# Who transposes the feed-forward inputs: SyncE's DMA for six tiles of nine, TensorE for three, with two output sums moved up

**Trace summary.** How to read it: one execution, slowest core, us unless ns; L and a number is a source line. 1 busy time by engine, 2 the same in 40 slices (tenths; PEclk the granted TensorE clock), 3 DMA queues, 4 the chain that set the end, 5 groups by cost and what they waited for, 6 DMA issues and landing times.

```text
span 1817.1 us, 26424 instructions; the slowest of 8 cores (1811.2 to 1817.1 us)
## 1 busy us (share of the span) xinstructions
PE 1766.8 (97%) x9845; PEld 941.5 (52%) x9940; DVE 786.9 (43%) x1215; ACT 505.7 (28%) x935; POOL 134.2 (7%) x139
## 2 busy tenths in 40 slices
PE   5999999999999999999999999999999999999997
PEld 3465545544544556555555556565656565644443
DVE  6655525825523511242415150515051505158886
ACT  5645335645621410000000000000000000007787
POOL 1001221222000000000000000000000000000000
PEclk9999999999999999999999999999999999999999
DMA  9951497276564272534334352534344342567432
GB/s 255 233 142 36 155 216 140 37 145 96 173 160 66 41 127 47 85 55 72 69 63 77 54 86 47 87 53 76 64 68 72 60 81 48 95 116 142 97 86 93
DMA packets 66772, 177.91 MB, mean 98 GB/s; under 512 B 27476, under 2 KB 28884, under 8 KB 62808
## 3 DMA queue, kind: packets, MB, share of 16 engines
q0 software_dynamic: 28960, 108.60, 36.6%
q1 hardware_dynamic: 37400, 67.10, 11.7%
q10 hardware_dynamic: 288, 0.52, 0.1%
HBM read 259.90 MB, written 18.87 MB: 153 GB/s over the span
## 4 chain that ended last, share of the span: by engine, by line
PE 92%; DMA 2%; DVE 2%; issue 1%; ACT 1%; SPq 0%; DVEq 0%; ACTq 0%; POOLq 0%
PE pf L282 89%; DMA arena<-xp 2%; PE pf L287 1%; DMA arena<-w_k 1%; DVE arena L1836 1%; PE pf L462 0%; PE pf L390 0%; PE pf L450 0%; SPq L2424 0%; PE pf L520 0%; PE pf L342 0%; DVE arena L1707 0%; PE pf L483 0%; DVE arena L1914 0%; PE pf L484 0%
## 5 line engine op out<-in xcount | busy, mean ns | idle before, releaser
L282 PE MATMUL pf<-arena 128*128 128x512 bf16 (+2 forms) x8809 | 1690.8, 353 | 14.1 <-DVE arena L1796 4.0
L282 PEld LDWEIGHTS pf<-arena 128*128 128x128 bf16 x8904 | 866.6, 98 | 812.2 <-issue 26.9
L1826 DVE TENSOR_TENSOR arena<-pf,arena 128x384 bf16<-128x384 f32 x132 | 73.6, 558 | 606.9 <-PE pf L282 606.9
L1126 ACT ACTIVATE arena<-pf 128x384 bf16<-128x384 f32 x132 | 64.8, 491 | 894.4 <-PE pf L282 894.4
L1836 DVE TENSOR_TENSOR arena<-pf,arena 128x512 f32<-128x512 f32 x396 | 271.6, 691 | 64.4 <-DVE arena L1836 51.6
L2293 POOL DMA_DIRECT2D arena<-w_f x44 | 31.0, 704 | 677.0 <-PE pf L282 648.0
L287 PE MATMUL pf<-arena 128*128 128x128 bf16 x556 | 42.4, 230 | 20.2 <-DVE arena L1484 9.8
L287 PEld LDWEIGHTS pf<-arena 128*128 128x128 bf16 x556 | 36.9, 103 | 29.3 <-issue 23.8
L1484 DVE SCALAR_TENSOR_TENSOR arena<-arena 128x2048 bf16<-128x2048 f32 x17 | 39.9, 2349 | 19.4 <-ACT arena L868 19.4
L1796 DVE TENSOR_TENSOR arena<-pf,arena 128x512 f32<-128x512 f32 x36 | 24.5, 689 | 51.9 <-PE pf L282 51.9
L2336 POOL TENSOR_TENSOR arena<-arena 128x1024 f32<-128x1024 f32 x16 | 30.5, 1906 | 135.2 <-ACT arena L973 135.2
(11 more groups left out here) (169 smaller groups left out, 822.3 us busy)
## 6 DMA issues: line engine op xcount, KB each, us to landing
arena<-w_f POOLq DMA_DIRECT2D x44, 1024.0 KB, 12.7
arena<-w_f POOLq DMA_DIRECT2D x11, 2048.0 KB, 16.1
arena<-xm SPq DMA_DIRECT2D x18, 1024.0 KB, 11.8
arena<-w_tok POOLq DMA_DIRECT2D x8, 2048.0 KB, 24.7
arena<-xp SPq DMA_DIRECT2D x8, 1024.0 KB, 18.9
arena<-st SPq DMA_DIRECT2D x16, 512.0 KB, 5.6
sso<-arena SPq DMA_DIRECT2D x16, 512.0 KB, 3.3
arena<-w_out POOLq DMA_DIRECT2D x4, 2048.0 KB, 22.2
```

The costliest lines, as they stand in the source:

```text
L282: mm = nc.tensor.matmul(o, lhsT=lhs(k), rhs=rhs(k), start=k == 0, stop=k == nk - 1)
L1126: nc.scalar.activation(out=m.sg[q % 2][:, 0:n], in_=src[:, 0:n], func=AF.Silu).then_inc(s.act_sg.mark(u, c, gi, drains=("f1", u, c, gi, 0) ...
L1826: nc.vector.tensor_tensor(out=m.hT[fb % 2][:, j, t0 * 128:t1 * 128], in0=src[:, 0:n], in1=m.sg[q % 2][:, 0:n], op=ALU.mult).then_inc(s.dve ...
```

**Timings so far.**

| what | before |
|---|---|
| median of 3 runs | 1816.98 us |
| the profiled execution | 1818.12 us |
| its span, slowest core (all cores) | 1817.1 us (1811.2 to 1817.1) |
| TensorE busy | 1766.8 us, 97% of the span |
| VectorE busy | 786.9 us, 43% |
| ScalarE busy | 505.7 us, 28% |
| share of the chain that ended last, TensorE | 92% |
| granted TensorE clock, mean of the cores | 0.993 to 0.997 |

**Computes.**

```python
h = h + jnp.concatenate([o, m], axis=-1) @ w_out      # output projection, residual add
f = rmsnorm(h, g_ffn)
gate, up = split_cols(f @ w_ffn_in, (D_FF, D_FF))     # 2048 -> 2 x 5632
h = h + (jax.nn.silu(gate) * up) @ w_ffn_out
```

**Patch.** SyncE issues two transposing DMAs for each of tiles 0 to 5, from `xf` straight into `catO` and `catM`; `f_tr` and `f_copy` stay for tiles 6, 7 and 8. ScalarE's `f_norm` of tiles 2 to 7 now waits for the DMA of the tile two before it, and `ffn_in` waits for the DMAs of its tiles. Apart from that, VectorE does `add_o(0, 0, 1)` ahead of `mixed(8)` and `add_o(1, 0, 1)` ahead of `mix_out(8)`; before, both stood behind `mix_out(8)`.

```diff
@@ TensorE, ffn_in
             for t in range(t0, t1):
-                pe.wait_ge(s.act_f, s.act_f.at("fT", t))
-                pe.wait_ge(s.dve_f, s.dve_f.at("fT", t))
+                if t < 6:
+                    pe.wait_ge(s.ld_fT[t % 2], s.ld_fT[t % 2].at(t))
+                else:
+                    pe.wait_ge(s.act_f, s.act_f.at("fT", t))
+                    pe.wait_ge(s.dve_f, s.dve_f.at("fT", t))
@@ TensorE, order
     for t in range(1, NT):
         o_proj(t, 2, 3)
-        if t >= 2:
-            f_tr(t - 2)
+        if t == 8:
+            f_tr(6)
@@ ScalarE, f_norm
-        if t >= 2:
-            bank("ft", t - 2, 1)
+        if t == 8:
+            bank("ft", 6, 1)
+        elif t >= 2:
+            used(s.ld_fT[i], t - 2)
@@ ScalarE, order
     for t in range(2, NT):
-        f_copy(t - 2)
+        if t == 8:
+            f_copy(6)
         f_norm(t)
@@ VectorE, order
     for t in range(1, NT):
+        if t == 8:
+            add_o(0, 0, 1)
         mixed(t)
         if t + 2 < 8:
             bias_v(t + 2)
         mix_out(t - 1)
+    add_o(1, 0, 1)
     mix_out(8)
-    for t in range(8):
+    for t in range(2, 8):
         add_o(t, 0, 1)
...
         add_o(t, 2, 3)
         f_norm(t)
-        if t >= 2:
-            f_copy(t - 2)
+        if t == 8:
+            f_copy(6)
@@ SyncE
+    def turn_f(t):
+        used(s.dve_f, "xf", t)
+        filled("op", t, 3)
+        for hf in range(2):
+            nc.sync.dma_start(out=(m.catO, m.catM)[hf][:, t, :, :], in_=m.xf[t % 2][:, hf * 1024:(hf + 1) * 1024],
+                              transpose=True).then_inc(s.ld_fT[t % 2].mark(*((t,) if hf else (t, "half")), by=16), 16)
...
     residual(7)
+    for t in range(6):
+        turn_f(t)
```

More of the change, by code:

```diff
@@ L2691, in build_nc @@
             s.ld_wsm = sig("ld_wsm")
+            s.ld_fT = [sig("ld_fT%d" % i) for i in range(2)]
             s.ld_gffn = sig("ld_gffn")
```

**Predicted.** TensorE was taken to bound the kernel in the output projection. From 1817 us, gains of 12 us and a DMA delay of 33 us gave 1838 us, range 1804 to 1845.

**Outcome.** Slower: a run takes 1.3% more time than it did.

The kernel became slower: 1840.76 us (median of 4 runs) against 1816.83 us (median of 4); the ratio is 1.0126, 95% interval 1.0112 to 1.0141. Ratios, here and in the experiments, leave out runs in which the cores of a die or a pair ran at a clearly lower granted clock. The three runs left here took 1837.9, 1839.54 and 1841.98 us. Beside the experiments the kernel before was run again; its median there is 1817.12 us (25 runs).

A forecast was written before the change was run, and what follows sets the result against it.

The forecast's parts named there:

- That the DMA would not keep up with TensorE's new pace: Normalising chain: transposing DMAs slowed by two weight bursts make tiles 7 and 8 some 33 us late to TensorE.
- The gains: TensorE, output projection: sums moved up save about 6.8 us, six fewer transposed tiles about 5.3; together 12 us.
- The sum: Whole kernel: 1817 us less 12 us gained plus 33 us lost gives 1838 us.
- the delay: Tile 7, which reuses tile 5's buffer, and tile 8 reach TensorE some 33 us late.
- 14 us behind after the first burst: Tile 0's transposes land near 600; ScalarE wants the buffer for tile 2 at 587, so the chain falls 14 us behind.
- Its rate of recovery: Normalising chain takes 6.4 us a tile against TensorE's 6.9, so it regains only half a microsecond a tile.
- its chance of 0.52 for slower: Whole kernel: chances of 0.38 faster, 0.10 within 0.2% and 0.52 slower.
- The collision with the second burst: Tile 5, normalised at about 625, meets 4 MB of weights filling the DMA for some 28 us; transposes land near 655.
- The rival: Small transposing packets pass the first burst within about 15 us, nothing meets the second: 1805 us; chance of faster 0.38.

**Why the prediction was right.**

*That the DMA would not keep up with TensorE's new pace.* Right, and this is the main cause of the measured 1840.76 us: a 256 KB transposing DMA that shares the DMA engines with a 4 MB burst of weights lands about when the burst ends, and the normalising chain (ScalarE and VectorE, which make each tile's normalised input) waits for it twice. The first wait (tile 2 for tile 0's buffer) lasted 16 to 18 us; the second (tile 7 for tile 5's) 26 to 32 us on the cores that ended late. Between the bursts the same transfers took 3.2 us. When the second burst was held until tile 5's transposes had landed, the kernel took 1816.66 us; when five buffers in place of two removed the waits and left the slow transfers, it took 1806.03 us. So the first wait costs about 10.6 us, and the second 22.9 us against 1839.54, the middle one of the changed kernel's three times (1837.9, 1839.54 and 1841.98 us). The first figure is rough: with every core of these two traces counted from its first burst to its end, the difference is 8.7 us (medians of eight cores), and the rest is how early the slowest core came there.

*The gains.* The two output sums moved up were put at 6.8 us and measured 6.5 alone (1810.62 against 1817.12). The transposes taken from TensorE were put at 5.3 us; five buffers against the sums alone give 1810.62 - 1806.03 = 4.6 us. Together 11.1 us, forecast 12.

*The sum.* 1817 - 12 + 33 = 1838 us was forecast. The runs give 11.1 us for the gains and 10.6 + 22.9 = 33.5 us for the delay. These parts are differences between the same medians and add up to 1839.5 by construction; what the forecast had right are the two terms. It put the chain 14 us behind after the first burst, and it was 13 on the core that ended last (ScalarE reached tile 2 at 589.7, where tile by tile it would have been at 576.5). Its rate of recovery held too: 6.4 us a tile against 6.9.

*Where it was lucky.* That the slowest core met the second burst was a close thing. By the forecast tile 5 was to be normalised at about 625 us, and the second burst to be released 5 us earlier than before, where the slowest core's timeline has it at 629.75:

```profile
629.75 0.74 POOL L2302 DMA_DIRECT2D arena<-w_f  x1 [55.76 <-PE pf L282]
```

That is 624.7 against 625. On the core that ended last the two came at 614.0 and 614.2 us. One microsecond less behind would have let that core escape as four others did, and the forecast's steps were not that exact; its chance of 0.52 for slower says as much.

*What was not seen.* The collision with the second burst was forecast as an outcome of the whole kernel. It is one of each core: four of eight cores escaped it, and a lead of 25.9 us ahead of the second burst was enough where 24.9 was not. The time counts the slowest of eight, so one core that does not escape suffices; in each of the three runs four did not, one of each pair of neighbouring cores, so the outcome was surer than the chance of 0.52 given to slower.

*The rival.* The other way out was that the transposes' small packets get through the first burst within 15 us. That was wrong for a 4 MB burst (21 to 24 us) and right for a 2 MB burst (10.9 us, with half of the first burst held back). In the changed kernel 12,672 more packets carry 3.15 MB, about 250 bytes each, while the weights' packets carry about 3.9 KB (8.39 MB in 2,144). The Trainium skill, page "DMA: Bandwidth & Descriptors", section "Queues, rings and completion order", says that each DMA engine takes turns between its queues packet by packet; the trace agrees, for in 14 us of the first burst the weights' queue moved 614 packets and the transposes' queue 612. At one for one, the 1,056 packets of a 256 KB transpose need about as many weight packets beside them, and a 4 MB burst has about 1,072. The small packets are therefore what makes the transpose slow, not what gets it through. No run here changed the packets' size, so how much sooner larger ones would land is not shown. The Trainium skill, page "Advanced Engine Details and Errata", section "X-Bar Transpose (TRN2)", calls transposing DMAs as fast as regular ones; in the profile of before a 256 KB transpose took 3.3 us and a plain 256 KB store 3.1 us (medians), and beside one burst of 4 MB a transpose took 29.7 us and two plain 512 KB loads, issued just behind it on the same queue, 27.7 and 28.6 us.

**What to carry to other kernels.**

Before work moves from an engine to a DMA, look at what else the DMA engines carry at that moment: a small transfer issued into a burst of weights should be budgeted at the rest of the burst, not at its duration alone. Count packets and not only bytes: here the queues moved one packet for one, 250 bytes against 3.9 KB. A slow transfer costs only what waits for it, so look for the buffer that is reused behind it; three more buffers turned a loss of 23 us into a gain of 11. With several cores read every core's span: a wait that half of the cores just miss shows in the slowest one only as a large, unexplained number.

**What the runs showed that was not expected.**

The two outcomes of one program. Cores whose release for tile 2 came 25.9 us or more before the second burst ended at 1808 to 1812 us, those with 24.9 us or less at 1834 to 1841, and which cores they were changed from run to run, with one late core in each pair of neighbours in all three runs that count; why by pairs is not shown. And SyncE itself was held up: one issue of a transposing DMA took 1.3 us (median), but up to 18.1 us while the first burst ran, so that later transfers of the same queue would have been issued late as well; no run here tests what that costs.
